# Sums of squares of the query features by column groups, and the first six rows of each expert stage gathered in the stage before it

## The diff under test

1. The squared features of four groups are kept. One set of four products per four groups, each in its own strip of 32 output partitions and with a stationary operand of 32 columns (a column of ones at place 0 or 1, zeros elsewhere), sums the squares with the tokens along the free axis. After eight groups ScalarE copies the bank to SBUF, and one small product per tile turns the sums so that the tokens are on the partitions again. The products with one moving column are gone.
2. GpSimd issues the first six rows of tile 0 in stage "pick", as soon as their indices are there (`pk_idx`) and the last but one weight block has been used; the rest follow in stage "expert" as before. Slots go by the row's number within the stage, in an order in which the first six are those that nothing in the rest of stage "pick" uses.
3. `q2T` moves to the place of `junk`; a buffer `norms` takes part of its old place.

```diff
--- before.py
+++ after.py
@@ -50,6 +50,7 @@
 R_RING = 6
 R_ARENA = 4
 R = R_RING + R_ARENA
+EARLY = 6
 NB = PK // 2
 DB = 4
 HALF = D // 2
@@ -222,7 +223,7 @@
     if kind == "merge":
         return dict(mod_rest=1, gate_diag=1, gate_b=4, gate_copied=4)
     if kind == "pick":
-        return dict(pk_score=16, pk_scopied=16, pk_var=2, pk_std=2, pk_top=1, pk_idx=1,
+        return dict(pk_score=16, pk_norm=4, pk_ncopied=2, pk_nturned=2, pk_scopied=16, pk_var=2, pk_std=2, pk_top=1, pk_idx=1,
                     gate_diag=1, gate_b=4, gate_copied=4)
     if kind == "expert":
         return dict(ex_dot=nq * PK, ex_gelu=nq * NB, ex_coef=nq * NB, ex_diag=nq * PK, ex_sums=nq * PK,
@@ -263,6 +264,8 @@
         iota = sb("iota", [P, TOPK])
         mod_row = sb("mod_row", [P, 512])
         pick4 = sb("pick4", [P, 2])
+        pick8 = sb("pick8", [P, 2, 4])
+        one_col = sb("one_col", [P, 2, 32])
         mod_raw = sb("mod_raw", [P, 6 * KC, 2])
         mod_col = sb("mod_col", [P, 6, KC, 2])
         scale_col = sb("scale_col", [P, 2, KC, 2])
@@ -426,20 +429,19 @@
 
             a = carve()
             tok, idx, gval, rstd = a(NT * D), a(NT * PK), a(NT * PK), a(64)
-            rows = a(R_ARENA * 2 * D)
+            rows, junk = a(R_ARENA * 2 * D), a(2 * D)
             return dict(tok=tok.rearrange("p (t d) -> p t d", t=NT),
                         idx=idx.bitcast(I32).rearrange("p (t k) -> p t k", t=NT),
                         gval=gval.rearrange("p (t k) -> p t k", t=NT), rstd=rstd,
-                        rows=[rows[:, 2 * D * n:2 * D * (n + 1)] for n in range(R_ARENA)]
-                        + [row_ring[:, n, :] for n in range(R_RING)],
+                        rows=[rows[:, 2 * D * n:2 * D * (n + 1)] for n in range(R_ARENA)],
 
                         skT=rows[:, 0:2048].rearrange("p (g n) -> p g n", g=16),
                         qT=rows[:, 2048:3072].rearrange("p (b k) -> p b k", b=2),
-                        q2T=rows[:, 3072:4096].rearrange("p (b k) -> p b k", b=2),
+                        norms=rows[:, 3072:3584],
                         hot_first=rows[:, 6144:7168].rearrange("p (m j) -> p m j", j=TOPK),
                         cand_first=rows[:, 7168:8192].rearrange("p (h m) -> p h m", h=E_HEADS // 2),
                         gdiag=rows[:, 4096:6144].rearrange("p (s d) -> p s d", s=2),
-                        junk=a(2 * D).rearrange("p (b d) -> p b d", b=2),
+                        junk=junk.rearrange("p (b d) -> p b d", b=2), q2T=junk.rearrange("p (b k) -> p b k", b=4),
                         diag=a(DB * P).rearrange("p (b t) -> p b t", b=DB), acc=a(D),
                         dots=a(PK), gel=a(PK), coef=a(PK), gb=a(2 * D).rearrange("p (s d) -> p s d", s=2),
                         s=oT[:, :, :].rearrange("p c (g n) -> p (c g) n", n=P)
@@ -453,6 +455,15 @@
                         si=a(256).bitcast(U32).rearrange("p (g k) -> p g k", g=16),
                         k12=a(256).bitcast(U32).rearrange("p (w k) -> p w k", w=2),
                         k12f=a(256).rearrange("p (w k) -> p w k", w=2))
+
+        def row_slots(l):
+
+
+            in_arena = arena_peer()["rows"]
+            last = RUN_UNITS[RUNS.index(("pick", l))][-1] % RING
+            in_ring = {s: [row_ring[:, 2 * s, :], row_ring[:, 2 * s + 1, :]] for s in range(RING)}
+            early = [x for s in range(RING) if s != last for x in in_ring[s]]
+            return in_arena[2:4] + early + in_arena[0:2] + in_ring[last]
 
         block = ctx.enter_context(nc.Block())
 
@@ -501,7 +512,15 @@
 
         @block.gpsimd
         def _(pool):
-            arena_loads = [0]
+            table = t["peer_uv"].rearrange("l e w -> (l e) w")
+
+            def gather(e, slots, i, k, g):
+
+                pool.indirect_dma_start(
+                    out=slots[k % R], out_offset=None, in_=table,
+                    in_offset=bass.IndirectOffsetOnAxis(ap=e["idx"][:, i, k % PK:k % PK + 1], axis=0),
+                ).then_inc(row_in[g % R], 16)
+
             for r, (kind, l) in enumerate(RUNS):
                 at = At(r)
                 meet_before(pool, r)
@@ -530,12 +549,19 @@
                     pool.dma_start(g["diag2"], t["diag2"]).then_inc(S["arena_in"], 16)
                     pool.dma_start(g["lvl"], t["lvl"]).then_inc(S["arena_in"], 16)
                     pool.dma_start(g["w2"], t["wa2"][l][:, hp, :, :]).then_inc(S["arena_in"], 16)
+                elif kind == "pick":
+                    e, slots = arena_peer(), row_slots(l)
+                    first = BASES[r + 1].get("ex_sums", 0)
+                    pool.wait_ge(S["pk_idx"], at("pk_idx", 1))
+                    pool.wait_ge(S["gate_b"], at("gate_b", 4))
+                    pool.wait_ge(S["group_done"], UNITS[RUN_UNITS[r][-2]]["free_after"])
+                    for k in range(EARLY):
+                        gather(e, slots, 0, k, first + k)
                 elif kind == "expert":
-                    e = arena_peer()
+                    e, slots = arena_peer(), row_slots(l)
                     nq = q_tiles(l)
-                    table = t["peer_uv"].rearrange("l e w -> (l e) w")
                     first = BASES[r].get("ex_sums", 0)
-                    for k in range(nq * PK):
+                    for k in range(EARLY, nq * PK):
                         i, g = k // PK, first + k
                         if k % (PK // 2) == 0 and k > 0:
 
@@ -543,10 +569,7 @@
                         if g >= R:
 
                             pool.wait_ge(S["ex_sums"], g - R + 1)
-                        pool.indirect_dma_start(
-                            out=e["rows"][g % R], out_offset=None, in_=table,
-                            in_offset=bass.IndirectOffsetOnAxis(ap=e["idx"][:, i, k % PK:k % PK + 1], axis=0),
-                        ).then_inc(row_in[g % R], 16)
+                        gather(e, slots, i, k, g)
                 pool.drain().then_inc(S["phase_end"], 1)
 
 
@@ -928,22 +951,43 @@
                         if gr >= 3:
                             pe.wait_ge(S["pk_scopied"], at("pk_scopied", gr - 2))
                         for i in range(nq):
-                            nc.tensor.matmul(bank[7][:, gr * nq + i:gr * nq + i + 1],
-                                             a["q2T"][:, gr % 2, P * i:P * (i + 1)], ones[:, 0:1],
-                                             start=True, stop=True)
                             last = nc.tensor.matmul(bank[4 + gr % 3][:, P * i:P * (i + 1)],
                                                     a["qT"][:, gr % 2, P * i:P * (i + 1)], a["skT"][:, gr, :],
                                                     start=True, stop=True)
                         last.then_inc(S["pk_score"], 1)
+
+                    def norm_sums(c):
+
+                        if c == 2:
+                            pe.wait_ge(S["pk_var"], at("pk_var", 1))
+                        for g in range(4):
+                            last = nc.tensor.matmul(bank[7][32 * g:32 * g + 32, 0:nq_tok], one_col[:, c % 2, :],
+                                                    a["q2T"][:, g, 0:nq_tok], start=(c % 2 == 0), stop=(c % 2 == 1))
+                        last.then_inc(S["pk_norm"], 1)
+
+                    def norm_turn(half):
+
+                        pe.wait_ge(S["pk_ncopied"], at("pk_ncopied", half + 1))
+                        for i in range(nq):
+                            last = nc.tensor.matmul(bank[7][:, 8 * i:8 * i + 8], a["norms"][:, P * i:P * (i + 1)],
+                                                    pick8[:, :, :].rearrange("p c g -> p (c g)"), start=True, stop=True)
+                        last.then_inc(S["pk_nturned"], 1)
 
                     for gr in range(16):
                         features_major(upq[gr // 4], gr % 4, P * (gr % 4), P, hT, nq_tok)\
                             .then_inc(S["group_done"], 1)
                         if gr >= 1:
                             score(gr - 1)
+                        if gr >= 4 and gr % 4 == 0:
+                            norm_sums(gr // 4 - 1)
+                        if gr == 9:
+                            norm_turn(0)
+                    pe.wait_ge(S["evac_act"], GROUPS[UNITS[upq[3]]["at"][3]][1])
+                    norm_sums(3)
                     score(15)
+                    norm_turn(1)
                 elif kind == "expert":
-                    e = arena_peer()
+                    e, slots = arena_peer(), row_slots(l)
                     first = BASES[r].get("ex_sums", 0)
                     for k in range(nq * PK):
                         i, g = k // PK, first + k
@@ -952,7 +996,7 @@
                         pe.wait_ge(S["ex_diag"], g + 1)
                         for c in range(2):
                             last = nc.tensor.matmul(bank[i % 2 + 2 * c][:, :], e["diag"][:, g % DB, :],
-                                                    e["rows"][g % R][:, D + 512 * c:D + 512 * (c + 1)],
```

(19 more changed lines are left out.)

## The computation

```python
def _peer(h, p):                       # h: tokens x 1024, after the second modulated RMSNorm
    u_tab, v_tab = p['peer_u'], p['peer_v']          # 16384 x 1024 each, f32
    def block(xb):
        q = _rmsnorm((xb @ p['w_pq']).reshape(PEER_BLOCK, 8, 2, 128), p['pq_g'])
        s = jnp.einsum('tphd,phnd->tphn', q, p['sub_keys']).astype(jnp.float32)
        s1, i1 = lax.top_k(s[:, :, 0], 16)
        s2, i2 = lax.top_k(s[:, :, 1], 16)
        cand = (s1[..., :, None] + s2[..., None, :]).reshape(PEER_BLOCK, 8, 256)
        cidx = (i1[..., :, None] * 128 + i2[..., None, :]).reshape(PEER_BLOCK, 8, 256)
        top, pos = lax.top_k(cand, 16)
        idx = jnp.take_along_axis(cidx, pos, axis=-1)
        g = jax.nn.softmax(top, axis=-1).astype(xb.dtype)
        u = u_tab[idx]
        v = v_tab[idx]
        act = jax.nn.gelu(jnp.einsum('td,tpkd->tpk', xb, u), approximate=False)
        return jnp.einsum('tpk,tpkd->td', g * act, v)
...
def _layer(x, ctx, c_act, cctx_act, p, cos, sin, last):
...
    h = _modulate(x, p['norm1'], sh1, sc1)
    hc = _modulate(ctx, p['norm1'], csh1, csc1)
    y, yc = _token_mixers(h, hc, p, cos, sin, last)
    x = x + g1 * y
    h2 = _modulate(x, p['norm2'], sh2, sc2)
    if last:
        return x + g2 * _peer(h2.reshape(B * S, D), p).reshape(B, S, D), ctx
...
    out = _peer(jnp.concatenate([h2.reshape(B * S, D), hc2.reshape(B * L, D)], axis=0), p)
```

## Where the time went without the edit

| what | value |
|---|---|
| time, median of 3 runs | 3847.49 us (3844.01 to 3850.39) |
| profiled execution, its own time | 3852.3 us |
| profiled execution, span | 3850.5 us |
| TensorE busy | 3124.9 us, 81% |
| VectorE busy | 1966.9 us, 51% |
| ScalarE busy | 783.5 us, 20% |
| GpSimd busy | 901.2 us, 23% |
| software (indirect) DMA queue | 815.86 MB, 51.7% of the span of 16 engines |
| granted TensorE clock, mean | 0.96 |

### Profiler output for the unedited kernel

The page is one execution under the profiler, slowest core; times in us unless marked ns, Lnnn a source line. Parts: engine busy times, 40 slices in busy tenths (PEclk is TensorE's granted clock), DMA queues, the critical chain, the costliest instruction groups (busy, mean ns, idle before and its releaser), DMA issues. The chain is left out here.

```text
span 3850.5 us, 28574 instructions
## 1 busy us (share of the span) xinstructions
PE 3124.9 (81%) x9562; PEld 1537.3 (40%) x9562; DVE 1966.9 (51%) x4458; ACT 783.5 (20%) x2116; POOL 901.2 (23%) x826
## 2 busy tenths in 40 slices
PE   5989898999796777777777777698998986777776
PEld 3444545444452222222222222344557772222222
DVE  1365534011236676666767665444442146676754
ACT  1245332100211111111111111133332021111111
POOL 0010000000004444444444444101000004444443
PEclk8989999999898999999999999899999998999999
DMA  5112423221209999999999999512533419999998
GB/s 194 34 36 80 175 101 109 82 89 58 69 1 399 421 421 421 413 421 416 412 418 411 421 409 419 237 57 71 206 119 103 143 66 375 421 420 420 411 421 333
DMA packets 226888, 985.58 MB, mean 256 GB/s; under 512 B 18882, under 2 KB 71028, under 8 KB 128436
## 3 DMA queue, kind: packets, MB, share of 16 engines
q0 software_dynamic: 113792, 815.86, 51.7%
q1 hardware_dynamic: 110928, 167.26, 13.0%
q10 hardware_dynamic: 2020, 0.62, 0.1%
HBM read 982.64 MB, written 1.05 MB: 255 GB/s over the span
## 5 line engine op out<-in xcount | busy, mean ns | idle before, releaser
L954 PE MATMUL banks<-ring,arena 128*128 128x512 f32 x1840 | 869.9, 618 | 290.3 <-ACT arena L1285 290.3
L954 PE MATMUL banks<-arena 128*128 128x512 f32 x1232 | 577.1, 612 | 232.7 <-ACT arena L1285 232.5
L1783 DVE SCALAR_TENSOR_TENSOR arena<-ring,arena 128x1024 f32<-128x1024 f32 x460 | 560.3, 1225 | 382.4 <-DMA ring<-in_peer_uv,arena 379.5
L546 POOL DMA_INDIRECT arena<-in_peer_uv,arena x308 | 347.1, 1127 | 1476.9 <-DVEq L1815 1051.8
L546 POOL DMA_INDIRECT ring<-in_peer_uv,arena x460 | 520.8, 1132 | 625.1 <-PE banks L954 604.6
L954 PEld LDWEIGHTS banks<-ring,arena 128*128 128x128 f32 x1840 | 340.0, 194 | 819.1 <-ACT arena L1285 466.6
L1285 ACT ACTIVATE arena<-ident,arena 128x128 f32<-128x128 f32 x768 | 266.3, 394 | 1598.3 <-DVE arena L1790 1598.3
L616 PE MATMUL banks<-hT,ring 128*128 128x512 f32 (+1 forms) x1536 | 531.1, 500 | 2.8 <-ACTq L1289 2.8
L1783 DVE SCALAR_TENSOR_TENSOR arena<-arena 128x1024 f32<-128x1024 f32 x308 | 374.9, 1225 | 268.6 <-DMA arena<-in_peer_uv,arena 266.6
L954 PEld LDWEIGHTS banks<-arena 128*128 128x128 f32 x1232 | 225.4, 192 | 581.8 <-ACT arena L1285 315.5
L616 PEld LDWEIGHTS banks<-hT,ring 128*128 128x128 f32 x1536 | 293.3, 193 | 217.7 <-issue 195.2
(11 more groups left out here) (218 smaller groups left out, 2680.2 us busy)
## 6 DMA issues: line engine op xcount, KB each, us to landing
ring<-in_w_mod SPq DMA_DIRECT2D x24, 2048.0 KB, 9.2
ring<-in_w_in SPq DMA_DIRECT2D x34, 1024.0 KB, 5.4
ring<-in_w_in SPq DMA_DIRECT2D x16, 2048.0 KB, 8.1
ring<-in_w_pq SPq DMA_DIRECT2D x8, 2048.0 KB, 8.4
ring<-in_w_oc SPq DMA_DIRECT2D x8, 1024.0 KB, 7.9
ring<-in_w_out SPq DMA_DIRECT2D x4, 2048.0 KB, 7.9
ring<-in_peer_uv,arena POOLq DMA_INDIRECT x460, 13.7
arena<-in_peer_uv,arena POOLq DMA_INDIRECT x308, 13.6
```

The source lines that it names most:

```text
L546: pool.indirect_dma_start(out=e["rows"][g % R], out_offset=None, in_=table, in_offset=bass.IndirectOffsetOnAxis(ap=e["idx"][:, i, k % PK:k ...
L954: last = nc.tensor.matmul(bank[i % 2 + 2 * c][:, :], e["diag"][:, g % DB, :], e["rows"][g % R][:, D + 512 * c:D + 512 * (c + 1)], start=(k ...
L1783: v.scalar_tensor_tensor(out=e["junk"][:, g % 2, :], in0=e["rows"][g % R][:, 0:D], scalar=1.0, in1=e["tok"][:, i, :], op0=ALU.mult, op1=AL ...
```

## Timing with the edit

New time over old: 0.9955, so close to no change.

| | before | changed kernel |
|---|---|---|
| time, median | 3848.55 us (6 runs, 3844.01 to 3851.72) | 3832.37 us (6 runs, 3828.15 to 3835.63) |
| profiled execution: its own time, span | 3852.3, 3850.5 us | 3832.26, 3830.5 us |
| TensorE busy | 3124.9 us | 3108.1 us |
| ScalarE, VectorE, GpSimd busy | 783.5, 1966.9, 901.2 us | 785.3, 1965.6, 911.3 us |

The ratio is 0.9955 with a 95% interval of 0.9945 to 0.9965: faster by 16 us (13.5 to 21). The forecast was 3823 us, 24.4 us faster.

What follows compares the result with a forecast made beforehand. The prediction took the expert stages as bound by gather traffic. Early rows 12.5 + 2.4 us plus TensorE's saving 7 + 2.5 us made 24.4 us, giving 3823 us, range 3813 to 3834.

Steps and rivals of the forecast that it cites:

- bound by the gather traffic: Expert stages: in the first one's opening 243 us the DMA engines are busy 1.00 of the time at 416 GB/s.
- worth its full time: Gathers moved ahead of an expert stage: each row's 2.52 us is gained in full, up to the lead.
- TensorE's saving: Pick stages: strips replace one-column products holding TensorE for 27.1 us; gain 7 us first layer, 2.5 us last.
- The early rows: Six gathers issued in the pick stage, ahead of the expert stage: gain 12.5 us first layer, 2.4 us last.
- the gap of 2 to 3 us: First layer, after the meeting point: queues idle 2 to 3 us until the first slot comes free.
- the lead: Time by which the first gather can move ahead: 16 us in the first layer, 2.4 us in the last.
- The way to a slower time: Strips run one after another with waits and early rows are given back for late slots: about 3857 us; slower 0.02.

## Looking back

### Why the forecast held, and why the gain was two thirds of what was forecast

The change made the kernel faster by 16 us of 3848 us (ratio 0.9955, 0.9945 to 0.9965), where 24 us were forecast. The time, 3832.4 us, lies in the range of 3813 to 3834 us, within 2 us of its upper end. That it lies there is luck in part: a wait that the forecast did not have took 8.4 us of the gain, and the width of the range covered it. The main cause of the shortfall is that wait. GpSimd's last instruction of the pick stage, a drain behind the six early gathers, held the meeting point of all engines until the six rows had landed. The steps of the forecast, each with the number that shows it ("by the stages" means the lengths of the pick and expert stages in the profiled executions):

1. **The expert stages are bound by the gather traffic, and a row gathered ahead of them is worth its full time.** Right. The DMA share is 1.00 to 1.01 through the stages from 12 us behind their start, and in every kernel that was tried a layer gained, to within 2 us, the time by which its first gather was earlier, less the DMA idle time added behind it: 22.2 less 4.2 us against 17.1 measured in the first layer of the change, 5.0 less 3.9 against 0.9 in the last one.

2. **TensorE's saving, forecast as 7 us in the first layer and 2.5 us in the last.** The mechanism was right and the sizes near: with the new sums of squares and no early row the stages of the first layer got 7.9 us shorter and those of the last one 3.8 us. The one-column products had cost half of a group's 1.78 us in the first layer. Without them 16 groups save 0.89 us each, 14.2 us; the four sets of strips bring back 4.3 us and the two turns 1.9 us, which leaves 8.0 us. In the last layer VectorE sets the end, as forecast, and TensorE counts only up to VectorE's last wait for scores, which ended 3.3 us earlier. The four products of a set run side by side: eight records of 512 columns, each about 0.6 us long, end within 1.07 us. This is what the Trainium skill says in "TensorEngine Tiling (Array Packing)", Tiling Modes: with all 128 rows and 32 columns there are four tiles that work independently. The trace agrees for these products.

3. **The early rows, forecast as 12.5 us in the first layer and 2.4 us in the last.** This is the step that failed. The terms were too large, because a wait was left out: that of the meeting point for GpSimd's drain. In the last layer even the sign was wrong. By the stages, the early rows brought 9.2 us in the first layer and cost 2.9 us in the last (the change against the change without them), so 6.3 us instead of 14.9. The whole times show no gain from them at all, 3832.4 us with the six rows and 3831.0 us without; they carry up to 11 us of difference in stages with unchanged code, so the stages are what is judged. GpSimd signals the meeting point by a drain behind the six gathers, and that drain waits until they have landed: 16.4 us, ending 0.7 us after the last packet, against 34 ns without a gather in flight and 8.7 us behind two gathers. In the last layer VectorE was through at 3162.1 us, yet no engine could go on before 3179.2 us. GpSimd could not issue the seventh gather either, so the queues stood idle for about 4 us more in each layer. With the drain put ahead of the early gathers, and nothing else changed, the kernel took 3818.8 us instead of 3832.4; its stages were 8.4 us shorter, the added idle DMA time was gone, and the early rows were worth 13.2 and 1.5 us, close to the 12.5 and 2.4 us forecast. In the first layer that closeness is luck in part: the first gather led by 14.0 us (against the kernel without early rows) and not by 16, and the gap of 2 to 3 us did not come. In the last layer the lead was 1.6 us instead of 2.4. So a row gathered ahead had its full price, and the stage's last instruction was overlooked.

4. **A gap of 2 to 3 us while the first slot comes free after the meeting point.** A gap did come, but its cause was another. With the drain ahead the queues had 0.6 us of idle time in the first 120 us of the first layer, so the softmax, the table loads and the first dot products left no gap that counts. The 4 us are the drain's.

5. **The way to a slower time, strips one after another and slots that come free too late.** Neither came: the strips overlap, and the expert stages are shorter by 13.9 and 14.8 us in the change.

The drain could have been read before the change. In the trace of the kernel before, GpSimd's drain takes 18.2 and 17.2 us behind the last gathers of the two expert stages and 9.6 us in a stage in which it had issued direct DMAs, but 0.03 to 0.05 us in the stages in which it had issued none (0.4 us in the very first). The first expert stage's, and the one behind direct DMAs:

```profile
L550 POOLq DRAIN  x1: 18167/18167/18167, 2438.7 to 2438.7; - x1
...
L550 POOLq DRAIN  x1: 9629/9629/9629, 2605.2 to 2605.2; - x1
```

Neither cost anything: the first ended at 2456.9 us, while VectorE worked until 2464.6 us, and behind the other the engines had more than 60 us of work left (the stage met at 2679.6 us). The Trainium skill, "PSUM — Partial Sum Buffer", Engine vs sequencer instructions, says that a drain waits for the engine to go fully idle. Here it waited for more than GpSimd's own work: the last issue in the last pick stage ended at 3168.0 us, and the drain 11.3 us later, with the landing of the rows.

What stays open: by the medians the drain cost 13.6 us and by the pick and expert stages 8.4 us, and the kernel without early rows was 16.6 us faster than before by its median and 11.7 us by its stages. The stages with unchanged code differ by up to 11 us between profiled executions; why is not shown.

### What to carry to other kernels

When work is moved ahead of a meeting point, look at what the moving engine does between that work and its signal: a drain behind a transfer turns a transfer that should overlap into a wait for everybody. Send the signal first where the transfer has a semaphore of its own, as it has here. In a stage bound by traffic, count a change by two numbers from the trace: how much earlier the first transfer starts, and how long the queues are idle behind it.

### What the runs showed of the hardware

- GpSimd's drain ends only when the transfers it issued have landed: 16.4 us behind six gathers of 1.05 MB, 8.7 us behind two, 34 ns behind none; its end came 0.7 us after their last packet in both layers of the change, and 0.4 and 0.5 us after it behind two gathers. Behind the last gathers of the expert stages of the kernel before it came 4.4 and 2.5 us after it; why later is not shown.
- Four products with 32-column stationary operands in four strips of output partitions overlap: 1.07 us for eight records of 0.6 us.
- TensorE's last product of the last pick stage ended at 3158.0 us in the change. Its granted clock was 0.50 (1.2 GHz) in the windows from 3160 to 3188 us and 1.00 (2.4 GHz) from 3192 us on, after TensorE had work again from about 3185 us. With the drain ahead the clock was at 0.50 too from 3164 to 3176 us, beside a DMA share of 1.01 to 1.02, so it set nothing there.
- The same products at half the granted clock for nearly 4 us more moved the end of a stage that waits for them by about 2 us (the last pick stage of the kernel with the early rows and the old sums of squares, against the same stage of the kernel before).
